# A two-layer decoder with a product-key expert layer: in three weighted-sum stages TensorE takes every other slot

### Which function is being tuned?

```python
q = (xb @ w_q).reshape(BLOCK, PEER_HEADS, 2, PEER_HALF)
s = jnp.einsum('thcd,hcnd->thcn', q, sub_keys).astype(jnp.float32)
...
best_s, best_j = lax.top_k(cand_s.reshape(BLOCK, PEER_HEADS, -1), PEER_TOPK)
eidx = jnp.take_along_axis(cand_i.reshape(BLOCK, PEER_HEADS, -1), best_j, axis=-1)
g = jax.nn.softmax(best_s, axis=-1)
ue = u[eidx]
ve = v[eidx]
act = jax.nn.gelu(jnp.einsum('thkd,td->thk', ue, xb).astype(jnp.float32), approximate=False)
return jnp.einsum('thk,thkd->td', (g * act).astype(ve.dtype), ve)
```

### Which lines change?

In phases 1, 3 and 5 PE takes part in the weighted sum. `SHARED` gives the first slot of a stage from which it does: 4 in phase 1, 60 in phases 3 and 5. From there on the odd slots are PE's and the even ones stay DVE's: 62 slots in phase 1 and 34 in each of the other two, 130 in all. For a slot of PE's, ACT writes a 128x128 matrix that has the tokens' weights of that slot on its diagonal (`diagonals`; 8 such matrices take turns, in free parts of KT and A), and PE multiplies it with the whole row, in four matmuls of 128x512 that add up in PSUM banks 4 to 7 (`weigh_part`, called by `key_scores` behind the key scores). When a stage's last slot is done, DVE adds the four banks to X once (`merged`). POOL waits for each place of the ring by its own user: `pe_freed` or `ring_free`. At the end ACT's `squares(7)` and its copy of X into banks 4 to 7 wait for the last merge, so their order is turned round, and the dots of phase 6 wait for the copy of H alone.

```diff
+SHARED = {1: 4, 3: 60, 5: 60}
+DIAGS = 8
...
+def on_pe(phase, n):
+    return n % 2 == 1 and n >= SHARED.get(phase, SLOTS)
...
+        part = bank(4, 4)
+        diag = [t[:, at + i * P:at + (i + 1) * P] for t, at in ((KT, 512), (A, 1408)) for i in range(DIAGS // 2)]
...
-                    pool.wait_ge(ring_free, phase * SLOTS + n + 1)
+                    of, at = divmod(phase * SLOTS + n - RING, SLOTS)
+                    if on_pe(of, at):
+                        pool.wait_ge(pe_freed, shared_before(of, at + 1))
+                    elif of >= 0:
+                        pool.wait_ge(ring_free, dve_before(of, at + 1) + RING)
...
+            def diagonals(phase, n0, n1):
+
+                act.wait_ge(wgt_ready, (phase + 1) // 2)
+                for n in range(n0, n1):
+                    if not on_pe(phase, n):
+                        continue
+                    k = shared_before(phase, n)
+                    if k >= DIAGS:
+                        act.wait_ge(pe_freed, k - DIAGS + 1)
+                    nc.scalar.activation(diag[k % DIAGS], ident[:, :], ACT.Identity,
+                                         scale=wgt[:, n:n + 1]).then_inc(diag_ready, 1)
...
                 if b:
                     gelus(0, 0)
+                    diagonals(1, SHARED[1], 88)
                 gate_exp(0, b)
+                if b:
+                    diagonals(1, 88, SLOTS)
...
-                act.wait_ge(ring_free, RING + 2 * SLOTS * (b + 1))
+                act.wait_ge(merged, b + 1)
                 squares(3 + 2 * b)
...
                 copy_queries("wq1", b)
+                diagonals(3 + 2 * b, SHARED[3 + 2 * b], 112)
                 gate_exp(1, b)
+                diagonals(3 + 2 * b, 112, SLOTS)
...
+            def weigh_part(phase):
+
+                for n in range(SHARED[phase] + 1, SLOTS, 2):
+                    k = shared_before(phase, n)
+                    pe.wait_ge(diag_ready, k + 1)
+                    pe.wait_ge(landed[n % RING], landings(phase, n))
+                    for c in range(4):
+                        last = nc.tensor.matmul(bank(4 + c), diag[k % DIAGS], ring[:, n % RING, c * CH:(c + 1) * CH],
+                                                start=(n == SHARED[phase] + 1), stop=(n == SLOTS - 1))
+                    last.then_inc(pe_freed, 1)
...
                 last.then_inc(rs_done, 1)
+                weigh_part(phase)
                 pe.wait_ge(routed, count)
...
+                if phase in SHARED:
+                    if on_pe(phase, i * PEER_K + s):
+                        return
+                    dve.wait_ge(ring_free, dve_before(phase, i * PEER_K + s) + RING)
...
+                if phase in SHARED:
+                    dve.wait_ge(pe_freed, shared_before(phase, SLOTS))
+                    V.tensor_tensor(X[:, b, :], part, X[:, b, :], ALU.add).then_inc(merged, 1)
+                    dve.wait_ge(merged, (phase + 1) // 2)
```

More of the change, by code:

```diff
@@ L97, in gains_loaded, with shared_before, dve_before @@
     return 1 + sum(NORMS[i][0] != NORMS[i - 1][0] for i in range(1, n + 1))
+def on_pe(phase, n):
+    return n % 2 == 1 and n >= SHARED.get(phase, SLOTS)
+def shared_before(phase, n=0):
+    return sum(on_pe(p, m) for p in SHARED for m in range(SLOTS if p < phase else n if p == phase else 0))
+def dve_before(phase, n=0):
+    return phase * SLOTS + n - shared_before(phase, n)
 def norm_before(n):
@@ L218, in program, with landings @@
         last_h, last_x = bank(0, 4), bank(4, 4)
+        part = bank(4, 4)
+        diag = [t[:, at + i * P:at + (i + 1) * P] for t, at in ((KT, 512), (A, 1408)) for i in range(DIAGS // 2)]
+        def landings(phase, n):
+            return 16 * ((phase * SLOTS + n) // RING + 1)
         x_loaded, gain_loaded, small_loaded = sem("x_loaded"), sem("gain_loaded"), sem("small_loaded")
@@ L250, in program @@
         lifted = sem("lifted")
+        wgt_ready, diag_ready, pe_freed, merged = sem("wgt_ready"), sem("diag_ready"), sem("pe_freed"), sem("merged")
         vec_step, act_step, pool_step = sem("vec_step"), sem("act_step"), sem("pool_step")
@@ L584, in _ @@
                 nc.scalar.copy(bank(c), H[:, 1, c * CH:(c + 1) * CH]).then_inc(lifted, 1)
+            act.wait_ge(merged, 3)
+            squares(7)
             for c in range(4):
                 nc.scalar.copy(bank(4 + c), X[:, 1, c * CH:(c + 1) * CH]).then_inc(lifted, 1)
-            act.wait_ge(ring_free, RING + 6 * SLOTS)
-            squares(7)
             gelus(1, 1)
-            act.wait_ge(ring_free, RING + 8 * SLOTS)
+            act.wait_ge(ring_free, RING + dve_before(8))
             nc.scalar.activation(H[:, 1, :], last_x, ACT.Square, accum_out=stat[:, 0, 1:2]).then_inc(sq_done, 1)
@@ L731, in attention, with key_scores @@
                 pe.wait_ge(pv_copied, q0 + n)
-            def key_scores(keys, count):
+            def weigh_part(phase):
[7 more added lines that the diff above has]
+                    last.then_inc(pe_freed, 1)
+            def key_scores(keys, count, phase):
                 for g in range(2 * PEER_H):
@@ L792, in _ @@
             pe.wait_ge(chunk_copied, copied_before("wq0", 1) + 4)
-            key_scores(PKT0, 2)
+            key_scores(PKT0, 2, 1)
             for b in range(NB):
@@ L840, in _ @@
                 pe.wait_ge(chunk_copied, done + 4)
-                key_scores(PKT1, 3 + b)
+                key_scores(PKT1, 3 + b, 3 + 2 * b)
         @block.vector
@@ L1038, in dot @@
             def dot(b, phase, i, s, to):
-                dve.wait_ge(ring_free, i * PEER_K + (phase * SLOTS + s + RING))
+                dve.wait_ge(ring_free, i * PEER_K + (dve_before(phase) + s + RING))
                 dve.wait_ge(landed[s % RING], i * 32 + 16 * (phase * SLOTS // RING + s // RING + 1))
@@ L1045, in weigh @@
             def weigh(b, phase, i, s, weight):
-                dve.wait_ge(ring_free, i * PEER_K + (phase * SLOTS + s + RING))
+                if phase in SHARED:
+                    if on_pe(phase, i * PEER_K + s):
+                        return
+                    dve.wait_ge(ring_free, dve_before(phase, i * PEER_K + s) + RING)
+                else:
+                    dve.wait_ge(ring_free, i * PEER_K + (dve_before(phase) + s + RING))
                 dve.wait_ge(landed[s % RING], i * 32 + 16 * (phase * SLOTS // RING + s // RING + 1))
@@ L1068, in expert_dots @@
                             dot(b, phase, i, s, dots16[:, s:s + 1])
-                        dve.wait_ge(ring_free, i * PEER_K + (phase * SLOTS + PEER_K + RING))
+                        dve.wait_ge(ring_free, i * PEER_K + (dve_before(phase) + PEER_K + RING))
                         V.tensor_copy(dots[:, bass.ds(i * PEER_K, PEER_K)], dots16[:, :]).then_inc(dots_saved, 1)
                     dve.wait_ge(dots_saved, PEER_H + 1)
-                dve.wait_ge(ring_free, (phase + 1) * SLOTS + RING)
+                dve.wait_ge(ring_free, dve_before(phase + 1) + RING)
                 V.tensor_copy(wgt[:, 0:1], dots[:, 0:1]).then_inc(dots_ready, 1)
                 dve.wait_ge(gelu_ready, o + 1)
-                link(V.tensor_tensor(wgt[:, :], gelu[:, :], gate[:, b, :], ALU.mult))
+                V.tensor_tensor(wgt[:, :], gelu[:, :], gate[:, b, :], ALU.mult).then_inc(wgt_ready, 1)
+                dve.wait_ge(wgt_ready, o + 1)
             def expert_sum(b, phase, between=None):
@@ L1246, in _ @@
             norm(7)
+            dve.wait_ge(lifted, 4)
+            expert_dots(1, 1, 6)
             dve.wait_ge(lifted, 8)
-            expert_dots(1, 1, 6)
             expert_sum(1, 7)
```

### What did one profiled run look like?

How to read it: one execution, slowest core, us unless ns; L and a number is a source line. 1 busy time by engine, 2 the same in 40 slices (tenths; PEclk the granted TensorE clock), 3 DMA queues, 4 the chain that set the end, 5 groups by cost and what they waited for, 6 DMA issues and landing times.

```text
span 3588.8 us, 15961 instructions
## 1 busy us (share of the span) xinstructions
PE 1185.5 (33%) x4612; PEld 812.5 (23%) x4612; DVE 2756.6 (77%) x2783; ACT 174.4 (5%) x361; POOL 1871.9 (52%) x1042
## 2 busy tenths in 40 slices
PE   7999744544000053145550034135553000000000
PEld 3786631344000021121550011132253000000000
DVE  0030498775999877996749986998585999999998
ACT  1111000000000000000000000010000010000000
POOL 0020257475777864774646685577383663333332
PEclk9999967776555566567775566557676555555555
DMA  6336699997998999999978899899997889999998
GB/s 234 114 125 211 243 413 412 414 414 314 364 372 345 418 415 414 380 408 413 403 307 324 322 415 414 336 373 410 394 414 284 334 332 422 422 422 422 422 422 340
DMA packets 255045, 1288.02 MB, mean 359 GB/s; under 512 B 22785, under 2 KB 26881, under 8 KB 122497
## 3 DMA queue, kind: packets, MB, share of 16 engines
q0 software_dynamic: 147728, 1074.86, 73.7%
q1 hardware_dynamic: 107248, 212.37, 16.1%
HBM read 1285.05 MB, written 2.10 MB: 359 GB/s over the span
## 4 chain that ended last, share of the span: by engine, by line
DMA 34%; DVE 33%; PE 17%; issue 12%; POOL 2%; ACT 1%; DVEq 0%; SPq 0%; PEldq 0%; ACTq 0%
DVE X L1049 15%; DVE ps L1049 8%; PE ps L625 8%; DMA HT<-in_peer_wq 6%; DMA HT<-in_w_out 4%; PE ps L641 4%; PE ps L621 4%; DMA ring<-in_peer_u,eidx 4%; DMA MT<-in_w_out 3%; DMA PR<-in_w_out 3%; DMA PR<-in_peer_wq 3%; DMA A<-in_peer_wq 3%; DMA PR<-in_w_uq 2%; DMA MT<-in_w_uq 2%; POOL ring L431 2%
## 5 line engine op out<-in xcount | busy, mean ns | idle before, releaser
L431 POOL DMA_INDIRECT ring<-in_peer_v,eidx x512 | 938.0, 1832 | 724.7 <-DVE X L1049 408.2
L431 POOL DMA_INDIRECT ring<-in_peer_u,eidx x512 | 902.0, 1762 | 671.1 <-DVE dots L1041 476.6
L1041 DVE CUSTOM_DVE_ANT_0 kdup<-ring,H 128x2048 bf16<-128x2048 f32 x384 | 880.1, 2292 | 132.2 <-DMA ring<-in_peer_u,eidx 124.7
L1049 DVE SCALAR_TENSOR_TENSOR X<-ring,wgt,X 128x2048 f32<-128x2048 f32 x384 | 903.0, 2352 | 81.9 <-DMA ring<-in_peer_v,eidx 71.2
L1049 DVE SCALAR_TENSOR_TENSOR ps<-ring,wgt,ps 128x2048 f32<-128x2048 f32 x128 | 301.5, 2355 | 20.3 <-DVE ps L1049 6.0
L1041 DVE CUSTOM_DVE_ANT_0 kdup<-ring,ps 128x2048 bf16<-128x2048 f32 x128 | 292.7, 2287 | 12.8 <-DVE dots L1070 4.3
L604 PE MATMUL ps<-ident,H 128*128 128x128 f32 x144 | 29.0, 387 | 654.7 <-DVE H L876 653.6
L625 PE MATMUL ps<-PR,MT 128*128 128x512 f32 x240 | 166.6, 861 | 166.5 <-DMA PR<-in_w_out 95.3
L621 PE MATMUL ps<-HT,PR 128*128 128x128 f32 x1024 | 160.7, 333 | 98.7 <-DMA PR<-in_peer_wq 96.1
L621 PEld LDWEIGHTS ps<-HT,PR 128*128 128x128 f32 x1024 | 156.5, 246 | 103.2 <-DMA PR<-in_peer_wq 95.0
L604 PEld LDWEIGHTS ps<-ident,H 128*128 128x128 f32 x144 | 26.4, 207 | 657.2 <-issue 657.2
(11 more groups left out here) (185 smaller groups left out, 1344.2 us busy)
## 6 DMA issues: line engine op xcount, KB each, us to landing
ring<-in_w_in SPq DMA_DIRECT2D x18, 2048.0 KB, 9.1
PR<-in_peer_wq SPq DMA_DIRECT2D x32, 1024.0 KB, 33.6
PR<-in_w_out SPq DMA_DIRECT2D x24, 1024.0 KB, 41.0
ring<-in_w_out SPq DMA_DIRECT2D x8, 2048.0 KB, 8.0
A<-in_peer_wq SPq DMA_DIRECT2D x16, 1024.0 KB, 39.2
A<-in_w_out SPq DMA_DIRECT2D x12, 1024.0 KB, 40.9
HT<-in_peer_wq SPq DMA_DIRECT2D x8, 1024.0 KB, 40.5
ring<-in_peer_u,eidx POOLq DMA_INDIRECT x512, 15.1
```

Of the source, the lines that this page charges most:

```text
L431: pool.indirect_dma_start(ring[:, n % RING, :], None, table, bass.IndirectOffsetOnAxis(eidx[:, b, n:n + 1], 0)).then_inc(landed[n % RING], 16)
L1041: V.tensor_tensor_reduce(out=junk, in0=ring[:, s % RING, :], in1=last_h if phase == 6 else H[:, b, :], scale=1.0, scalar=0.0, op0=ALU.mult ...
L1049: V.scalar_tensor_tensor(out=acc, in0=ring[:, s % RING, :], scalar=weight, in1=acc, op0=ALU.mult, op1=ALU.add).then_inc(ring_free, 1)
```

### What were the times without the change?

| what | value |
|---|---|
| time, median of 3 runs | 3591.7 us (3591.56 to 3592.82) |
| profiled execution, device time | 3590.58 us |
| its span, first to last instruction | 3588.8 us |
| PE busy | 1185.5 us, 33% |
| DVE busy | 2756.6 us, 77% |
| POOL busy | 1871.9 us, 52% |
| ACT busy | 174.4 us, 5% |
| read from HBM over the span | 1285.05 MB, 359 GB/s |
| mean granted TensorE clock | 0.651 of full speed |

### Faster or slower?

The edit saved 3.6% of the run time.

The changed kernel takes 3462.9 us (median of 4 runs, 3458.22 to 3465.71), the kernel before, beside it, 3591.7 us. The ratio is 0.9639, with an interval of 0.9623 to 0.9656: 3.6% faster, 129 us where 126 were predicted. The profiled execution took 3460.87 us, with a span of 3459.0.

What follows compares the result with a forecast made beforehand. Transfers bound most of the kernel, DVE three stretches of phases 1, 3 and 5. Gains of 38 + 44 + 44 = 126 us took the span from 3588.8 to 3463, median 3466 us; range 3440 to 3515.

Steps and rivals of the forecast that it cites:

- The three stretches: Parts of phases 1, 3 and 5 with router pieces: DVE holds transfers to 352, 303 and 304 GB/s; then transfers bind.
- Phase 1's window: Phase 1 up to its last router piece: 102.1 MB at 418 GB/s plus 8 us of rest, 252 instead of 290 us.
- The three windows: Router stretches of phases 1, 3 and 5: 38, 44 and 44 us less.
- Moved, not added: Ahead of phases 3 and 5's windows: three gathers, 3.1 MB, come 7.5 us later, query weights finish 7.5 us sooner; no term.
- The price of a slot on PE: Four matmuls of 128x512: 1.74 us at a granted clock of 1.00, 3.5 at about 0.50; PE keeps up, no term.
- 0.435 us each: Time of one 128x512 matmul at a granted clock of 1.00, read from 192 records as 83 / 191.
- the third rival: PE becomes the bound at 7.0 us a slot in phases 1, 3 and 5: +137 us, 3728 us; chance 0.05.
- The signs: Changed profile: phase 1's window over 400 GB/s, DVE some 60% busy, 520 new matmuls, PE slots of 1.7 to 3.9 us.
- Not POOL for PE: Sign: PE waits for `ring` arrivals; long POOL waits for PE's matmuls would show the forecast wrong.
- The small terms: ACT's 130 diagonals at 0.31 us and DVE's three merges at 2.8 us, counted as nothing; uncovered sum ends would cost 19 us.
- the filling of the transfers: Rival: transfers don't fill up, two users free the ring by turns; 373 GB/s, 64 us less, 3528 us; chance 0.18.
- no change: Rival: the three stages get shorter but the time comes back as a wait, transfers at their limit; 3590 us; chance 0.03.

Runs made afterwards that it cites:

- the first two experiments: Against the changed kernel, from `SHARED` on: DVE makes a scratch add before each of its own, 3576.3 us; DVE adds only 128 of 2048 columns, 3455.6 us.
- The runs of the parts: The changed kernel with only the last slot left to PE in the other stages: phase 1 alone 3558.0 us; phases 3 and 5 alone 3500.1 us.
- the later key scores: The changed kernel with the routing of phases 3 and 5 begun at place 18 instead of 15, PE from slot 72 on: 3463.6 us.

### Why was the prediction right?

**The three stretches are DVE-bound, the transfers the next bound: right**, shown by the first two experiments.

**The size: 126 predicted, 129 measured.** Phases 3 and 5 came to 140 us each as worked out (140.6 and 140.3). The first gather starts 3.7 us behind the key scores, before 5.95, so 2.2 us earlier where some 3 were expected. Phase 1's window was expected at 252 us and took 242. The step that was off there is its byte count: I took the 102.1 MB that flowed in the old window. Now 242 us x 404 GB/s = 97.8 MB flow up to the routing's end and 89 x 417 = 37.1 MB behind it, where it had been 75 x 413 = 31.0. Before, DVE lagged: when the routing ended, 104 rows of the stage had landed and 100 were used; now it is 100 and 99. So four rows more land in the tail. It also ends later behind the last of them: with PE's last slot and the merge the next dot starts 6.2 us after that landing, before 2.7. The two make the +13 us there. In phases 3 and 5 it is otherwise. There 52 rows land in the new windows, 52 and 53 in the old; what is missing at the routing's end (121 rows landed, before 124 and 125) are the three gathers less ahead of the window, and they land in the tails, which take 11.5 and 4.2 us more.

So that 126 and 129 lie so close is in part luck. The three windows gave 137 us and not 126. The tails took 29 us back, and the stretches ahead of phases 3 and 5 gave 23; the sum had put both at nothing.

**"Moved, not added": right in kind.** The stretches ahead of phases 3 and 5's key scores are 8.7 and 14.5 us shorter, more than the 7.5 us of the three gathers. The changed kernel also moves less there: 624 us x 397 GB/s = 247.7 MB from phase 2 to phase 3's key scores, before 634 x 399 = 253.0. The runs of the parts show whose gain it is: with phase 1 alone the two stretches take 634.3 and 660.5 us, about as before, with phases 3 and 5 alone 621.2 and 646.7, 12.6 us less each. Why that is more than 7.5 us, and why the stretch ahead of phase 3 gains less when all three stages are changed, stays open.

**The price of a slot on PE: wrong, and it did no harm.** The step that failed is "0.435 us each", from 192 records. In the trace a float32 matmul leaves two records: the key scores are 16 instructions in the order of the kernel and x32 in rows 8, and the 520 new matmuls are 1040. So a matmul of 128x512 is 0.87 us at a clock of 1.00 and a slot is 3.47 us, not 1.74. The rule that I set aside (the Trainium skill, FP8 and Floating Point Precision, TensorE Precision Notes: four passes for true float32) is borne out: 0.87 us at 2.4 GHz are some 2080 cycles for 512 columns, 4.1 each. A second error hid the first: I left the granted clock at 0.50, and PE, busy for 29.4 of every 40 us, was granted 1.00. The two errors cancel in the 3.5 us that the prediction used, and so "each slot 1.7 to 3.9 us" came true. The slowest slot above took 6.67 us at a granted clock of 0.55 on the mean, over the 5.9 to 6.0 at which the third rival begins, which had 0.05. No run held the clock low for a whole stage; by that rival's own sum the kernel would then have come out slower, and PE's doubled work, 6.9 us a slot at 1.00, shows about what that costs: 3693 us. Right sum, luck in this term: with the price of a slot corrected and the clock left at 0.50, that rival deserved far more.

**The signs.** DVE's waits, the 520 matmuls, PE's waits for arrivals and the rates came as said. DVE was busy for 173 of 242 us, 72%; the prediction said some 60%, though its own 172 of 252 are 68%. "Not POOL for PE" did not: POOL waited 242 us for PE's matmuls before gathers of v. With the transfers saturated that is no loss: a place comes free about when another row lands, and the queue of gathers stays filled (six on their way at 1050 us). A long wait of the issuing engine was no sign of harm here, with the rate at 421 GB/s.

**The small terms.** A diagonal takes ACT 0.40 us, not 0.31, and held nobody up: each of the 130 was done at least 1.3 us before its slot began on PE. A merge takes 2.29 us instead of 2.8, behind a wait of 3.96 us for PE's last slot, and wasn't wholly covered (the 6.2 us above against 2.7). Of the rivals, the filling of the transfers fell with 421 GB/s in the middle of phase 1, and no change with the stages of dots, which did not get longer by what the sums lost. The limit of about 358 GB/s (the Trainium skill, DMA: Bandwidth & Descriptors, Specifications, which halves a stack's 716 between two cores) did not bind this core, which ran alone: 372 GB/s on the mean of the whole span.

### What carries over to other kernels?

Where one engine holds saturated transfers back in a stretch, take off only as much of its work as lets them fill up: a quarter of the slots bought nine tenths of the gain of a half, and another 260 us off DVE bought some 7 us at most. Before pricing an engine that is to take over, count the trace's records against the program's instructions, and ask what clock the engine will have when it works, not which it has while it is idle. A window's bytes change with it: what had landed ahead of a late consumer is fetched behind the window once the consumer keeps up.

### What was unexpected of the hardware?

A float32 matmul shows as two records of half its length. The granted clock stood at 1.00 with PE busy for 29 of 40 us and waits of 1.30 us between its slots; with waits of 4.7 to 4.8 us it was 0.71 on the mean, and a slot took 5.3 us. Behind waits of 2.73 to 2.83 us slots took 3.67, 5.37 or 6.67 us. A gather's issue became cheaper beside a less busy DVE: 1616 ns on the mean instead of 1832, and in the 223 us of phase 1 1.87 us with DVE busy for 222 us, 1.40 with 158 and 1.02 with 71. And gathers that share the transfers with weight loads got one slot per 3.25 us, 323 GB/s, behind phase 1's routing (6.5 us for two) and ahead of the later key scores above.
